# Odd experts' slots filled from the top, two picks marked by one replacement, and unused products in the pauses of a router

**Trace summary.** One profiled execution on the slowest core, in us unless ns is written; L12 is line 12 of the kernel. 1 busy time (PEld: TensorE's weight loads), 2 busy tenths in 40 slices (PEclk: granted clock), 3 DMA queues, 4 the chain that ended last, 5 costly groups with the idle time before them and its releaser, 6 DMA issues.

```text
span 980.9 us, 11194 instructions
## 1 busy us (share of the span) xinstructions
PE 844.7 (86%) x4565; PEld 444.4 (45%) x4565; DVE 296.8 (30%) x840; ACT 191.6 (20%) x487; POOL 74.0 (8%) x58
## 2 busy tenths in 40 slices
PE   3999999989999899999788888888868778778874
PEld 3554444444545344455454444444434434444442
DVE  3136794345565523224511111111121101110110
ACT  4023122342443540022211111101101001100110
POOL 1000000000000000000121111101111101110101
PEclk9999999999999999999879999999989999999998
DMA  9970000443510950196689999999999999999993
GB/s 329 363 255 1 0 1 0 172 172 134 178 32 1 304 211 0 62 422 288 257 303 403 412 413 417 415 415 411 409 410 404 419 408 416 406 413 403 411 411 103
DMA packets 59693, 269.35 MB, mean 275 GB/s; under 512 B 6730, under 2 KB 18410, under 8 KB 33012
## 3 DMA queue, kind: packets, MB, share of 16 engines
q1 hardware_dynamic: 51360, 255.95, 65.8%
q0 software_dynamic: 6912, 8.41, 3.7%
q10 hardware_dynamic: 1364, 4.22, 1.1%
HBM read 264.35 MB, written 12.58 MB: 282 GB/s over the span
## 4 chain that ended last, share of the span: by engine, by line
PE 64%; DMA 25%; ACT 5%; DVE 4%; issue 1%; POOL 0%; POOLq 0%; DVEq 0%; SPq 0%; ACTq 0%
PE bank L1209 13%; DMA ring<-in_w_expert_down 10%; PE bank L942 8%; PE bank L965 7%; PE bank L1220 6%; PE bank L1076 6%; PE bank L1104 6%; PE bank L822 5%; DMA qk<-in_w_expert_down 5%; DMA late<-in_w_expert_down 3%; DMA r<-in_w_expert_down 3%; PE bank L1009 3%; PE bank L908 3%; PE bank L900 2%; PE bank L1038 2%; DMA hT<-in_w_expert_down 2%
## 5 line engine op out<-in xcount | busy, mean ns | idle before, releaser
L1209 PE MATMUL bank<-ring,scr 128*64 128x256 f32 x1056 | 120.4, 384 | 18.5 <-ACT scr L794 11.2
L1209 PEld LDWEIGHTS bank<-ring,scr 128*64 128x64 f32 x1056 | 75.7, 138 | 63.9 <-ACT scr L794 12.7
L965 PE MATMUL bank<-hT,ring 128*128 128x512 f32 x192 | 87.9, 594 | 2.1 <-ACT ring L657 2.1
L1699 DVE TENSOR_TENSOR scr<-bank,scr 128x256 f32<-128x256 f32 x32 | 13.6, 425 | 238.4 <-PE bank L1209 238.4
L942 PE MATMUL bank<-ring,hT 128*128 128x512 f32 x192 | 83.1, 593 | 1.1 <-ACT qk L651 1.1
L542 POOL DMA_INDIRECT out_y<-scr,row_i x32 | 49.9, 1559 | 409.4 <-DVE scr L1703 246.2
L822 PE MATMUL bank<-con,scr 128*128 128x128 f32 x368 | 60.3, 297 | 23.1 <-DVE scr L1699 19.5
L822 PEld LDWEIGHTS bank<-con,scr 128*128 128x128 f32 x368 | 46.9, 176 | 63.0 <-DVE scr L1699 34.0
L1703 DVE SCALAR_TENSOR_TENSOR scr<-bank,weights_out,bias_ada 128x512 f32<-128x512 f32 x32 | 24.0, 751 | 165.9 <-PE bank L1220 165.9
L1220 PE MATMUL bank<-ring,scr 128*64 128x512 f32 x256 | 60.2, 613 | 10.8 <-DMA ring<-in_w_expert_down 5.6
L942 PEld LDWEIGHTS bank<-ring,hT 128*128 128x128 f32 x192 | 36.3, 190 | 47.7 <-issue 45.0
(11 more groups left out here) (230 smaller groups left out, 966.5 us busy)
## 6 DMA issues: line engine op xcount, KB each, us to landing
ring<-in_w_expert_gate SPq DMA_DIRECT2D x17, 2048.0 KB, 16.0
ring<-in_w_expert_up SPq DMA_DIRECT2D x16, 2048.0 KB, 15.6
ring<-in_w_expert_down SPq DMA_DIRECT2D x16, 2048.0 KB, 16.1
qk<-in_w_expert_down SPq DMA_DIRECT2D x7, 2048.0 KB, 15.8
qk<-in_w_expert_gate SPq DMA_DIRECT2D x6, 2048.0 KB, 16.2
qk<-in_w_expert_up SPq DMA_DIRECT2D x6, 2048.0 KB, 15.7
ring<-in_w_in SPq DMA_DIRECT2D x5, 2048.0 KB, 10.0
ring<-in_w_ada SPq DMA_DIRECT2D x5, 2048.0 KB, 8.7
```

The lines of the kernel that those rows point to most:

```text
L965: last = mm(GATE_BANKS[u][:, :], wide(cG[n, half])[:, k, P * d:P * (d + 1)], hT[:, k], start=k == 0, stop=k == KD - 1)
L1209: last = mm(bank[2 + n][64 * h:64 * (h + 1), 0:256], xT[:, k, SLOTS * s:SLOTS * (s + 1)], w[:, k, 256 * h:256 * (h + 1)], start=k == 0, st ...
```

**Starting point.**

| what | value |
|---|---|
| median of the runs | 983.62 us |
| the profiled execution | 982.71 us |
| its span in the profile | 980.9 us |
| busy: PE, DVE, ACT, POOL | 844.7, 296.8, 191.6, 74.0 us |
| chain that ended last, by engine | PE 64%, DMA 25%, ACT 5%, DVE 4% |
| queue q1 (all plain loads) | 255.95 MB, 65.8% of 16 engines' span |
| queue q0 (indirect fetches and adds) | 8.41 MB in 6912 packets, 3.7% |
| an expert's 2 MB piece, issue to landing (`ring<-in_w_expert_down`) | 16.1 us, with three in flight |
| a 128x512 f32 product (L965) | 594 ns |
| last block's picks begin, first expert's transposes begin | 481.94, 494.21 us |

**Computes.**

```python
group_probs = softmax(hf @ w_group + b_group)             # 4 groups
g_sel = argmax(group_probs); p_group = max(group_probs)
e_logits = (einsum('td,gde->tge', hf, w_router) + b_router)[own group]   # 8 experts of the group
top_v, top_i = top_k(softmax(e_logits), 2)
top_v = top_v / sum(top_v)
combine = sum(one_hot(top_i) * top_v) * p_group
for grp in range(4):                                      # all 32 experts, f32
    a = einsum('td,edf->tef', hf, w_gate[grp])            # 1024 -> 512
    u = einsum('td,edf->tef', hf, w_up[grp])
    hid = silu(a) * u * cw[..., None]
    y = y + einsum('tef,efd->td', hid, w_down[grp])       # 512 -> 1024
```

**Modification.** A signed pick (+1 for an even expert, -1 for an odd one) and a starting value of 63 for odd experts make the same product count up from 0 or down from 63. Both picks are marked by one `match_replace` of the two largest logits. The cheap half of the picks now comes ahead of the one-hots, and the last block's shares come behind its slots. Six products of 128x512 go to an otherwise unused bank in the routing's last part.

```diff
+    odd = np.arange(NE) % 2
+    put("sign", 1 - 2 * odd)
+    put("flip", (SLOTS - 1) * odd)
...
             for u in range(2):
                 nc.gpsimd.memset(xg[u], 0.0).then_inc(xg_zero, 1)
+            pool.wait_ge(xg_zero, 2)
             pool.wait_ge(xn_stored, 16 * NB)
             pool.wait_ge(slots_dve, 2)
-            pool.wait_ge(xg_zero, 2)
...
-                last = mm(r, tri, picks[:, b], start=True, stop=b == 0)
-                if b:
-                    last = mm(r, ones, before[:, b], start=False, stop=True)
-                last.then_inc(rank_pe, 1)
+                mm(r, tri, picks[:, b], start=True, stop=False)
+                mm(r, ones, before[:, b], start=False, stop=True).then_inc(rank_pe, 1)
...
+            def idle_products(n):
+
+                for _ in range(n):
+                    mm(bank[5][:, :], ident, con[:, 0:512], start=True, stop=True)
+
             for b in range(NB - 1):
                 slot_ids(b)
+            idle_products(2)
             rank(NB - 1)
             slot_ids(NB - 1)
+            idle_products(2)
...
             mm(bank[7][:, P:P + NE], ones, per_part, start=True, stop=True).then_inc(rank_pe, 1)
+            idle_products(2)
             pe.wait_ge(row_dve, 1)
...
                 step(v.max(top8[:, :], r_masked))
+                if b == 0:
+                    mark(v.tensor_scalar(before[:, 0], C("flip"), 1.0 / P, None, ALU.mult))
+                step(v.memset(top8[:, 2:8], NOT_A_LOGIT))
+                step(v.match_replace(r_two, top8[:, :], r_masked, TAKEN))
+                v.scalar_tensor_tensor(picks[:, b], r_two, TAKEN, C("sign"), ALU.is_equal, ALU.mult).then_inc(m_dve, 1)
                 first_of(r_masked, top8[:, 0:1], r_hot[:, 0, b], NE, 1.0)
-                step(v.scalar_tensor_tensor(r_masked, r_hot[:, 0, b], 3 * NEG, r_masked, ALU.mult, ALU.add))
-                first_of(r_masked, top8[:, 1:2], r_hot[:, 1, b], NE, 1.0)
-                if b == 0:
-                    mark(v.memset(before[:, 0], 0.0))
-                v.tensor_tensor(picks[:, b], r_hot[:, 0, b], r_hot[:, 1, b], ALU.add).then_inc(m_dve, 1)
+                step(v.scalar_tensor_tensor(r_hot[:, 1, b], r_two, TAKEN, r_hot[:, 0, b], ALU.is_equal, ALU.subtract))
                 mark(v.tensor_scalar(tile_ids[:, :, b], r_hot[:, :, b], C("ids")[:, b:b + 1], None, ALU.mult))
+                if b < NB - 1:
+                    shares(b)
...
             pick_experts(NB - 1)
+            find_slots(NB - 1)
+            shares(NB - 1)
             v.tensor_tensor(per_part, before[:, NB - 1], picks[:, NB - 1], ALU.add).then_inc(count_dve, 1)
-            find_slots(NB - 1)
...
                 own_done()
+                step(v.tensor_tensor(r_cnt, r_cnt, C("sign"), ALU.mult))
+                step(v.tensor_tensor(r_cnt, r_cnt, C("flip"), ALU.add))
```

More of the change, by code:

```diff
@@ L54 @@
 TAKEN = -3e38
+NOT_A_LOGIT = 3e38
 SLOTS = 64
@@ L73 @@
                   ("prio", NE), ("over", MAXOVER), ("count", SLOTS),
-                  ("ids", 2 * NB), ("row0", 1)):
+                  ("ids", 2 * NB), ("row0", 1), ("sign", NE), ("flip", NE)):
     CONST[_name] = (_at, _at + _w)
@@ L251, in build_block @@
         r_masked, per_part, r_hotg, r_top = rw(8000, NE), rw(8032, NE), rw(8064, G), rw(8072, 8 * NB)
+        r_two = rw(8104, NE)
         r_top = r_top.rearrange("p (u b) -> p u b", u=8)
@@ L1566, in pick_experts, with shares @@
                 step(v.max(top8[:, :], r_masked))
-                first_of(r_masked, top8[:, 0:1], r_hot[:, 0, b], NE, 1.0)
-                step(v.scalar_tensor_tensor(r_masked, r_hot[:, 0, b], 3 * NEG, r_masked, ALU.mult, ALU.add))
-                first_of(r_masked, top8[:, 1:2], r_hot[:, 1, b], NE, 1.0)
-                if b == 0:
-                    mark(v.memset(before[:, 0], 0.0))
-                v.tensor_tensor(picks[:, b], r_hot[:, 0, b], r_hot[:, 1, b], ALU.add).then_inc(m_dve, 1)
-                mark(v.tensor_scalar(tile_ids[:, :, b], r_hot[:, :, b], C("ids")[:, b:b + 1], None, ALU.mult))
+                if b == 0:
[3 more added lines that the diff above has]
+                v.scalar_tensor_tensor(picks[:, b], r_two, TAKEN, C("sign"), ALU.is_equal, ALU.mult).then_inc(m_dve, 1)
+                first_of(r_masked, top8[:, 0:1], r_hot[:, 0, b], NE, 1.0)
+                step(v.scalar_tensor_tensor(r_hot[:, 1, b], r_two, TAKEN, r_hot[:, 0, b], ALU.is_equal, ALU.subtract))
+                mark(v.tensor_scalar(tile_ids[:, :, b], r_hot[:, :, b], C("ids")[:, b:b + 1], None, ALU.mult))
+                if b < NB - 1:
+                    shares(b)
+                dve.wait_ge(m_dve, b + 1)
+                if b < NB - 1:
+                    mark(v.tensor_tensor(before[:, b + 1], before[:, b], picks[:, b], ALU.add))
+            def shares(b):
+                lg, group = logits[:, b], r_top[:, 0, b:b + 1]
                 mark(v.tensor_scalar(rexp[:, G * b:G * (b + 1)], lg[:, 0:G], group, None, ALU.subtract))
@@ L1576, in pick_experts @@
                 mark(last) if b < NB - 1 else last.then_inc(rexp_dve, 1)
-                dve.wait_ge(m_dve, b + 1)
-                if b < NB - 1:
-                    mark(v.tensor_tensor(before[:, b + 1], before[:, b], picks[:, b], ALU.add))
             count = C("count").unsqueeze(1)
@@ L1669, in place_overflow @@
                 r_loc3 = r_loc.rearrange("p (b e) -> p b e", b=NB)
+                for row, op in (("sign", ALU.mult), ("flip", ALU.add)):
+                    step(v.tensor_tensor(r_loc3, r_loc3, C(row).unsqueeze(1).broadcast_to([P, NB, NE]), op))
                 step(v.tensor_scalar(r_le, r_loc3, float(SLOTS), None, ALU.is_ge))
```

**After the run.** Change in run time: -0.38%.

The changed kernel takes 979.05 us, the median of seven runs (978.45 to 983.23), against 983.62 us before. The ratio is 0.9962 with a 95% interval of 0.9953 to 0.9971: 3.7 us faster, between 2.9 and 4.6. The ratio goes by means and not by medians: two of the seven runs, 981.78 and 983.23 us, lift the mean of the changed kernel to 979.96 us, against 983.67 before. The profiled execution of the changed kernel has a span of 976.7 us, 4.2 less than before.

The account below looks back on a forecast made before the run. The prediction took one chain through VectorE, TensorE and a fetch, then the expert-weight stream, as the bound. It summed 983.6 - 1.25 - 1.75 - 4 = 976.6 us and predicted 976.5 us, 968 to 982.5 us eight times in ten.

Parts of the forecast that it names:

- Where the kernel is bound: Last block's picks to first expert, then the weight stream from about 510 us: a microsecond won early moves the end about as much.
- Picks, 1.25 us: Last block's routing: three VectorE instructions, about 0.75 us, replace eight (483.59 to 485.59 us) ahead of the rank product; 1.25 us won.
- Clock, 2.6 us if held, 1.75 counted: TensorE before and in the first expert, clock 0.50: six products holding it bring back 2.6 us; 1.75 counted.
- Slots, 4 us: Weight stream: adds of odd experts move to other partitions than those of even ones; 4 us counted of some 17.
- The bound of 17 us: Weight stream: pieces take 16.1 us, the last 14.74; beyond the indirect rows' 4.7%, some 17 us bounds uneven or small packets.
- The way to a slower kernel that the forecast named, 987 us: Top slots load DMA engines already finishing last, and products at 0.50 delay the transposes: about 987 us; slower given 0.08.

**Why the prediction held within its range, and which step failed.**

The cause of the 3.7 us is twofold. The slots of odd experts are filled from the other end, so that the stream of expert weights, which ends the kernel, takes 461.3 us instead of 464.0 (means of one execution each of four kernels). And six unused products hold TensorE's clock at full until the first expert, so that the stream starts 2.5 us earlier (its second piece at 500.59 instead of 503.12 us). With all slots filled from the bottom again the changed kernel took 982.60 us instead of 979.05, 3.5 us more (2.7 by the ratios to the kernel before); without the six products it took 981.76 us, 2.7 more (1.9 by the ratios). The two overlap and can't be added: an earlier start brings little while all slots are at one end. The kernel with the products and the new picks, but all slots from the bottom, started the stream 2.7 us earlier than the kernel before and was only 1.1 us faster by the ratio.

The forecast was 976.5 us, 7 us less than before; the median came 4.6 us lower, or 3.7 by the ratio, little more than half of it. The range of 968 to 982.5 us was wide enough to hold it.

- **Where the kernel is bound** (one chain through the routing, then the stream of weights, so that a microsecond won ahead of the first expert moves the end by one): right with the slots at both ends. With the products taken out, the second piece was issued 2.8 us later and the last one landed 3.3 us later. With all slots at one end it did not hold in full: the kernel before with the products alone issued that piece 2.3 us earlier and landed the last 1.3 us earlier.
- **Picks, 1.25 us**: this is the step that failed. The instructions were priced rightly (0.6 us instead of 2.0 from the maximum to the picks, and token numbers 1.05 us earlier), but the prediction took VectorE to be all that the fetch waits for. GpSimd waits also for the store of the normalized rows, which landed at 488.79 us, 1.17 us after the token numbers. In the kernel before that store landed at 488.1 us (issued at 482.42, 5.7 us long), half a microsecond ahead of the numbers at 488.67, and so was hidden. The transposes began only 0.14 us earlier. How long the store takes varies: in the profiled execution with all slots from the top it took 4.4 us, the fetch waited for the numbers, and the transposes began at 493.23 us, 0.98 earlier than before. With the old picks put back alone the ratio to before was 0.9965 against 0.9962: 0.3 us, uncertain by more than a microsecond.
- **Clock, 2.6 us if held, 1.75 counted**: the mechanism was right and the size near. The transposes went from 1.97 to 1.22 us, the first 64 products from 8.79 to 7.15, together 2.4 us; the 6.93 us of the second expert's products, which the forecast had taken as the goal, were not reached. The Trainium skill ("TensorE: Matmul & The Clock Gate", Part 1: The HAM clock gate) says that throttled is the default and activity releases it; the two traces agree, with 0.50 at 1.34 us of TensorE work in 486 to 490 us before and 1.00 at 2.68 us after.
- **Slots, 4 us**: that their order costs time was right, the size too large: 2.7 us by the streams and by the ratios, 3.5 by the medians. The bound of 17 us that it was cut from, taken from the time of a piece in the stream less that of the last piece, is no measure of uneven slots: with the slots at both ends a piece (`ring<-in_w_expert_down`) still takes 15.9 us, as against 16.1 before, and the last one 14.75. Nearly the whole gap is still there, and what makes it stays open.
- **The way to a slower kernel that the forecast named, 987 us**: of its first half, that the top slots load engines that finish last, nothing is shown: with all slots from the top the stream took 464.2 us and the kernel 983.18, with all from the bottom 464.7 and 982.60, and those two times are closer than their uncertainty. Its second half, that the products run at the low clock and hold up the transposes, did happen, but in the kernel before with the products alone: 3.58 us for a pair instead of 1.98, the transposes 0.8 us late, and 983.05 us in all, nothing won beyond the uncertainty (ratio 0.9997, 0.9986 to 1.0008). The products and the rest of the change together are worth more than apart.

Why one end costs more than both can be worked out only in part. Each expert has 17 to 54 of its 64 slots in use, 32 on average (counted from the reference's routing); the lowest 17 slots are in use for all 32 experts and those from 54 up for none. The Trainium skill ("DMA: Bandwidth & Descriptors", The descriptor swizzle) assigns the engines of a direct 1 MiB transfer to 128 partitions by partition, in groups of four. If the indirect rows follow that rule, which no row here shows, the busiest engine carries 712 KB of indirect rows with all slots from the bottom or from the top, 612 KB with the odd ones from the top, 575 KB with the direction swapped in every other pair, where 524 KB is even; at the 427 GB/s of the last three pieces (6.29 MB in 14.74 us), 26.7 for one engine, the 100 KB are an estimated 3.7 us. The stream's 2.7 us and the like times of all-bottom and all-top agree with it; against it stands that the further 1.4 us by swapping in every other pair were not seen (461.4 against 461.1 us). No row shows the engines one by one, so that uneven engines are the cause is argued; that the slots at one end are is shown.

**What to carry to other kernels.**

When the chain into a fetch is shortened, look at every wait ahead of it, not only at the one that ended last: here the next one, a store, ended half a microsecond ahead of it, and took most of 1.25 us in the profiled execution. Where short indirect rows share the DMA engines with a stream that sets the end, let the unused part of their tiles alternate; two rows of constants were worth 2.7 us here. Unused products in TensorE's pauses hold up the chain where they run at the low clock and do not fit the pause: test them together with what surrounds them, as alone they brought 0.3 us by the ratio and in the changed kernel 1.9 us.

**What the runs showed that was not expected.**

- The mean share of the 16 DMA engines was 1.02 in 560 to 600 us both before and after, although the stream could still be made 2.7 us shorter. A share at its full value is no proof that all engines carry an equal load.
- The products do not secure the clock in every execution. In the profiled one with the swapped pairs it fell at about 497 us, after all six had run, and in the one with the old picks at about 482 us, before the first had; in the changed kernel it was 1.00 from 482 to 510 us.
- An earlier start of the stream paid in full only with the slots at both ends. With all from the top it began 3.4 us earlier than before, and the kernel was no faster (983.18 us, ratio 0.9999).
- The same products took 1.98 us a pair at the full clock and 3.58 and 3.78 us where it fell. Work put in to keep the clock up costs the most just where it has failed.
